# Moving the units of places 0 to 60 forward, one query column ahead of the first row, and the state loads one block later

## The chip, the cores and the metric

The program runs on one core of one Trainium2 chip. The metric is device time in microseconds (us) of one execution, as the median over runs. Engines are called as in the profile: PE (TensorE), PEld (its weight loads), DVE (VectorE), ACT (ScalarE), POOL (GpSimd) and SP (SyncE, which here only issues DMAs).

## What is computed

One layer of a decoder for 512 prompt tokens and 64 sample tokens (8 sequences of 8), all in float32. What matters here, with D = 1024:

```python
h = modulate(rmsnorm(x, norm1), sh1, sc1)           # sh, sc, g: silu(c) @ w_ada + b_ada, in six parts
proj = h @ w_in                                     # columns: u | xb | yb | gate logits (2 D)
z = einsum(causal_means(u) - u, pool_mix) * pool_scale
xc = causal_conv4(xb)                               # state_conv ahead of the sample tokens
r, i = sigmoid(xc @ w_rg), sigmoid(xc @ w_ig)       # per head
a = exp(-8 * r * softplus(-lru_lambda))
hs = scan(h_t = a_t * h_(t-1) + sqrt(1 - a^2) * i * xc)
mix = (sigmoid(gate_a) * (z @ w_branch_a) + sigmoid(gate_b) * ((hs * gelu(yb)) @ w_branch_b)) @ w_out
x = x + g1 * mix
h = modulate(rmsnorm(x, norm2), sh2, sc2)
q = h @ w_q                                         # 8 heads, two halves of 128
# per head: top 16 of 128 keys in either half, top 16 of the 256 sums of two: 16 expert rows of 16384
w = softmax(best) * gelu(h . expert_u[idx])
y = x + g2 * sum(w * expert_v[idx])                 # then a last rmsnorm
```

Each token gathers 8 x 16 = 128 rows of expert_u and expert_v. The two tables are laid side by side in memory, so that one row of 8 KB holds both.

## The kernel before

The tokens are laid on 5 tiles: tile 0 holds the 64 sample tokens (two of their heads' halves on the 128 partitions), tiles 1 to 4 hold 128 prompt tokens each. For all that comes ahead of the expert rows they form two **groups**: group 0 is tiles 0 and 1 (192 columns of tokens), group 1 is tiles 2 to 4 (384 columns). Group 0 goes through the whole layer first, in the part of the program called `start`. Then the gather of expert rows begins, and the work of group 1 is done piece by piece between the rows.

**Places.** One gathered row step is 128 tokens x 8 KB = 1 MB, one expert per token. Two steps make a place. There are 288 places: 32 of tile 0 and 64 of each other tile, so tile 1 starts at place 32 and tile 2 at place 96. In a place:

- POOL issues two indirect DMAs (L639) into the row buffers. There are 8 row buffers (NROW), so the DMAs of a place wait until the rows of four places earlier are summed.
- DVE takes the dot product of each row's first half with the token (L1428).
- ACT takes the gelu of it (L995), multiplies it by the softmax weight (L997), and scales the row's second half (L1003).
- PE transposes the scaled row and adds it into the bank v_sum (`sum_pair`, L828; 8 matmuls per row).

How many sums a place has is set by `mode`. A place in neither list is "lone": two rows scaled by ACT, two sums on PE. A place in PAIRS has its second row added to the first by DVE (L1439), and one sum. In the range FOURS two places share one sum, with three additions on DVE. So these lists move work between PE, ACT and DVE.

**Units.** A unit is a piece of the other work: one column block of a matrix product (8 matmuls of 128 x 128 weights over 384 tokens; `xb`, `u`, `yb`, `mg`, `ba`, `bb`, `out`, `q`, all in `columns`, L740), a convolution (`conv`, DVE), the recurrence's gates (`rgig`, L754), its `tanh`, `exp` and `root` on ACT (the last two in `exp_rates`, L953, and `root_rates`, L962), the recurrence itself (`lru`, DVE, L1239 to L1262), the pooling (`pool`, DVE) and its product (`mix`, L767), the norm and scale of a group (`square`, ACT L888; `norm`, DVE L1164; `scale0` and `scale1`, DVE L1172; `shift0` and `shift1`, ACT L901), and the choice of experts of a quarter of the heads of a tile in six units: `keytop` (scores on PE, L804; top 8 on DVE, L1343), `keyrest`, `pairtop` (L1378 to L1381), `pairrest`, `number`, `index`. A unit is named by its kind and number, for the choice by tile and quarter (in the diff `choice_units(1, 2)` is quarter 2 of tile 1).

**The order is written out by hand.** `schedule()` fills a list of units per place: with `lay` (units and the place of each), with the table BY_PLACE, and with `pack`, which spreads units by the loads of a table, from a given place on. `staggered` then writes for each place: fetch, dots, weights and scalings of its two rows; the reads (on DVE and ACT) of the units that were made in the place before; the makes (on PE) of this place's units; then PE's sums. Each engine runs its own part of this one list in order, so that whatever an engine waits for holds all that stands behind it.

**Weights.** `weight_blocks` lists the weight blocks in the order of their first use. SP issues their loads in that order (`load_weights`, L594). Before the gather the blocks lie in the 8 row buffers, 1 MB each (t_uv_rows); from the query columns of group 0 on there are 3 buffers of 512 KB for columns (t_weights) and one small buffer for keys, gate and mix weights (in t_tok). A load waits for the last product that used its buffer, and the loads behind it on SP wait too. Blocks 0 to 3 and 4 to 7 are the weights of the first two quads of the modulation (L690); block 8 is the first block of w_in. Behind block 7 SP issues the three loads of the sample tokens' state (L604 to L606).

At the end of a tile, `final` reads the tile's sums on DVE (L1449 to L1453 for tile 0), and PE's first sum of the next tile waits for that.

## Time and profile before

| | |
|---|---|
| device time, median of 3 runs | 1887.1 us (1886.61 to 1889.54) |
| profiled execution | 1889.55 us, of which the span in the profile is 1887.7 us |
| TensorE clock granted, mean of the span | 0.837 |
| busy: PE, PEld | 1460.1 us (77%), 1159.3 us (61%) |
| busy: DVE, ACT, POOL | 1244.3 us (66%), 1093.2 us (58%), 703.7 us (37%) |
| moved by DMA | 730.15 MB, 387 GB/s over the span |
| of it expert rows (software queue) | 604.02 MB, 77.6% of the time of 16 DMA engines |
| POOL's fetches waiting for PE's sums | 731.6 us in all |

The page shows an average over stages that have different limits: until about 267 us group 0 is computed, then the rows come, and until about 860 us the work of group 1 lies between them. A busy share of the whole span says little here; the stretches do. Waits of POOL for PE's sums are no loss by themselves, as long as enough rows are under way for the DMA engines.

### The profile page before, as it was taken

What the parts mean: (1) busy time and instruction counts of PE and PEld (TensorE: products, weight loads), DVE (VectorE), ACT (ScalarE), POOL (GpSimd) and SP (SyncE); (2) the same over time, 40 slices, a digit from 0 to 9 for tenths busy, and PEclk for the clock granted to TensorE, in tenths of its full rate; (3) what the DMA queues carried; (4) which work ended last, traced back from release to release, by engine and by line L of the source; (5) the groups of instructions that cost most, each with busy time, mean ns of one, the idle gap of its engine ahead of it and who ended that gap; (6) DMA issues with size and microseconds to landing.
All of it is one profiled execution on the core that took longest, in us unless ns stands there. A gap on an engine that the chain in (4) does not pass through costs nothing.

```text
span 1887.7 us, 21495 instructions
## 1 busy us (share of the span) xinstructions
PE 1460.1 (77%) x7596; PEld 1159.3 (61%) x7596; DVE 1244.3 (66%) x2846; ACT 1093.2 (58%) x2079; POOL 703.7 (37%) x582
## 2 busy tenths in 40 slices
PE   5899988999999999889776666566666566666676
PEld 4799977667666555566565555455555456555555
DVE  3550247978888788757766676776666677666544
ACT  2511037646895432366666676676767667667665
POOL 0000023333334345434444455444444444345562
PEclk8999988999999999979998676776766776666766
DMA  9876559999999999999999999999999999999995
GB/s 387 341 269 212 200 211 417 417 394 365 418 385 409 418 413 419 418 359 415 420 419 421 420 421 421 421 419 420 417 421 417 421 416 405 420 422 421 420 421 218
DMA packets 121307, 730.15 MB, mean 387 GB/s; under 512 B 13552, under 2 KB 18160, under 8 KB 44784
## 3 DMA queue, kind: packets, MB, share of 16 engines
q0 software_dynamic: 82944, 604.02, 77.6%
q1 hardware_dynamic: 37104, 123.70, 17.2%
q8 instruction: 60, 0.98, 0.2%
q10 hardware_dynamic: 1152, 1.07, 0.2%
q14 instruction: 47, 0.39, 0.1%
HBM read 725.68 MB, written 3.06 MB: 386 GB/s over the span
## 4 chain that ended last, share of the span: by engine, by line
DMA 38%; PE 37%; DVE 12%; ACT 7%; issue 2%; POOL 2%; SPq 0%; DVEq 0%; POOLq 0%; ACTq 0%
DMA t_uv_rows<-in_expert_uv,t_arena 31%; PE bank L740 25%; PE v_sum L828 10%; DMA t_uv_rows<-in_expert_uv,t_idx 5%; DVE t_uv_rows L1428 5%; ACT t_uv_rows L1003 4%; POOL t_uv_rows L639 2%; DMA t_weights<-in_w_in 1%; ACT t_wts L997 1%; DMA t_uv_rows<-in_w_ada 1%; DVE t_uv_rows L1439 1%; PE bank L767 1%; ACT t_gelus L995 1%; PE bank L690 1%; ACT L995 0%
## 5 line engine op out<-in xcount | busy, mean ns | idle before, releaser
L828 PE MATMUL v_sum<-t_ident,t_uv_rows 128*128 128x128 f32 x4168 | 721.0, 338 | 373.4 <-ACT t_uv_rows L1003 353.3
L828 PEld LDWEIGHTS v_sum<-t_ident,t_uv_rows 128*128 128x128 f32 x4168 | 618.7, 176 | 488.5 <-ACT t_uv_rows L1003 441.4
L1428 DVE CUSTOM_DVE_ANT_0 t_uv_rows<-t_uv_rows,t_arena 128x1024 f32<-128x1024 f32 x384 | 468.3, 1226 | 324.1 <-DMA t_uv_rows<-in_expert_uv,t_arena 317.7
L639 POOL DMA_INDIRECT t_uv_rows<-in_expert_uv,t_arena x384 | 463.0, 1206 | 521.1 <-PE v_sum L828 478.6
L1003 ACT ACTIVATE t_uv_rows<-t_uv_rows,t_wts 128x1024 f32<-128x1024 f32 x521 | 598.6, 1149 | 17.0
L740 PE MATMUL bank<-t_arena,t_weights 128*128 128x384 f32 (+1 forms) x1536 | 482.2, 470 | 17.0 <-ACT t_arena L901 8.3
L639 POOL DMA_INDIRECT t_uv_rows<-in_expert_uv,t_idx x192 | 240.1, 1250 | 630.9 <-DVEq L1417 267.6
L740 PEld LDWEIGHTS bank<-t_arena,t_weights 128*128 128x128 f32 x1536 | 287.9, 196 | 176.9 <-issue 20.6
L995 ACT ACTIVATE t_gelus<-t_dots 128x1 f32<-128x1 f32 x576 | 114.0, 198 | 463.6 <-DVE t_dots L1428 462.3
L1428 DVE CUSTOM_DVE_ANT_0 t_uv_rows<-t_uv_rows,t_tok 128x1024 f32<-128x1024 f32 x192 | 230.2, 1223 | 70.6 <-DMA t_uv_rows<-in_expert_uv,t_idx 67.7
L740 PE MATMUL bank<-t_arena,t_uv_rows 128*128 128x192 f32 x1024 | 171.8, 331 | 3.5 <-DVEq L1179 2.6
L740 PEld LDWEIGHTS bank<-t_arena,t_uv_rows 128*128 128x128 f32 x1024 | 170.6, 194 | 4.6 <-issue 4.6
L997 ACT ACTIVATE t_wts<-t_gelus,t_arena 128x1 f32<-128x1 f32 x384 | 113.1, 295 | 12.4
L1439 DVE SCALAR_TENSOR_TENSOR t_uv_rows<-t_uv_rows,t_wts 128x1024 f32<-128x1024 f32 x55 | 70.6, 1283 | 12.9 <-ACT t_wts L997 11.2
L997 ACT ACTIVATE t_wts<-t_gelus,t_gsm 128x1 f32<-128x1 f32 x192 | 56.6, 295 | 6.2
L1308 DVE SCALAR_TENSOR_TENSOR t_arena<-t_arena,bank 128x192 f32<-128x192 f32 (+1 forms) x16 | 7.3, 454 | 65.4 <-PE bank L740 65.2
L1428 DVE DVE_READ_ACCUMULATOR2_ANT t_dots<- 128x1 f32 x576 | 47.3, 82 | 0.0
L931 ACT ACTIVATE t_arena<-bank,t_vecs 128x192 f32<-128x192 f32 (+1 forms) x32 | 16.0, 498 | 52.9 <-PE bank L740 52.8
L888 ACT ACTIVATE t_arena<-t_tok 128x192 f32<-128x192 f32 x16 | 5.1, 358 | 65.0 <-DVE t_tok L1319 61.4
L690 PE MATMUL bank<-t_uv_rows,t_silu_c 128*32 128x256 f32 x384 | 25.2, 418 | 17.5 <-DMA t_uv_rows<-in_w_ada 17.5
L995 ACT ACT_TABLE_LOAD x27 | 34.6, 1283 | 0.5
L690 PEld LDWEIGHTS bank<-t_uv_rows,t_silu_c 128*32 128x32 f32 x384 | 13.3, 119 | 27.3 <-issue 21.4
(195 smaller groups left out, 853.4 us busy)
## 6 DMA issues: line engine op xcount, KB each, us to landing
t_uv_rows<-in_w_ada SPq DMA_DIRECT2D x20, 1024.0 KB, 7.2
t_uv_rows<-in_w_in SPq DMA_DIRECT2D x20, 1024.0 KB, 9.8
t_weights<-in_w_in SPq DMA_DIRECT2D x40, 512.0 KB, 8.6
t_weights<-in_w_q SPq DMA_DIRECT2D x32, 512.0 KB, 7.8
t_uv_rows<-in_expert_uv,t_arena POOLq DMA_INDIRECT x384, 14.6
t_tok<-in_keys_t SPq DMA_DIRECT2D x20, 256.0 KB
t_uv_rows<-in_w_ada SPq DMA_DIRECT2D x8, 512.0 KB, 16.3
t_uv_rows<-in_w_branch_a SPq DMA_DIRECT2D x4, 1024.0 KB, 4.8
```

The lines of the kernel that those rows point to most:

```text
L639: pool.indirect_dma_start(out=row(r), out_offset=None, in_=A["expert_uv"], in_offset=bass.IndirectOffsetOnAxis(ap=idx_of(t)[:, n:n + 1], a ...
L690: ins = nc.tensor.matmul(bank[32 * q:32 * q + 32, 0:WB], silu_c[:, k, :], four[q][:, k, :], start=k == 0, stop=k == KT - 1, tile_position= ...
L740: ins = nc.tensor.matmul(bank[:, 0:n], w[:, k, :], src[:, k, :], start=k == 0, stop=k == KT - 1)
L767: ins = nc.tensor.matmul(bank[:, 0:n], w[:, k, j * P:(j + 1) * P], pooled[:, 2 * q + k, :], start=k == 0, stop=k == 1)
L828: ins = nc.tensor.matmul(v_sum[:, k * P:(k + 1) * P], v[:, k * P:(k + 1) * P], ident[:, :], is_transpose=True, start=r == of_tile[0] and k ...
L931: nc.scalar.activation(dst, bank[:, 0:n], ACT.Tanh, scale=0.5, bias=vec(("b_gate_a", "b_gate_b")[c // 8])[:, c % 8:c % 8 + 1]).then_inc(ta ...
L995: nc.scalar.activation(gelus[:, col(r)], dots[:, col(r)], ACT.Gelu_apprx_tanh).then_inc(gelu_done, 1)
L997: nc.scalar.activation(wts[:, col(r)], gelus[:, col(r)], ACT.Copy, scale=gsm_of(t)[:, n:n + 1]).then_inc(weight_done, 1)
L1003: nc.scalar.activation(v, v, ACT.Copy, scale=wts[:, col(r)]).then_inc(scaled_done, 1)
L1308: V.scalar_tensor_tensor(out=ga[:, c, :], in0=ga[:, c, :], scalar=1.0, in1=bank[:, 0:n], op0=ALU.add, op1=ALU.mult).then_inc(taken[kind], 1)
L1428: V.tensor_tensor_reduce(out=u, in0=u, in1=h2_rows(t), scale=1.0, scalar=0.0, op0=ALU.mult, op1=ALU.add, accum_out=dots[:, col(r)]).then_i ...
L1439: V.scalar_tensor_tensor(out=v, in0=v, scalar=wts[:, col(r + 1)], in1=row(r)[:, D:], op0=ALU.mult, op1=ALU.add).then_inc(added, 1)
```

## The change

It moves entries of the hand-written order, and one constant of SP's program:

- The sixteen query columns of group 0: column 8 goes into `start`, ahead of the first rows, and the others move up by one.
- The norm and scale of group 1 start one place earlier, and `scale1` and both shifts are put into place 5. The eight xb columns and the first six u columns stand one in each place from 6 to 19; `pack` put them from place 8 on, with none in place 16.
- The choice of experts of tiles 0 (quarters 2 and 3) and 1 and the units of BY_PLACE stand one or two places earlier; `lru1` has place 33 to itself, u6 and u7 move from places 35 and 36 to 34 and 35, place 45 has no unit, and from place 46 on the units stand where they stood.
- PAIRS now has places 7 to 13 (9 to 16 before), so place 16 gets a sum of its own; FOURS ends at place 80, so places 80 and 81 are lone.
- The three state loads are issued behind weight block 8 instead of block 7.

```diff
--- before.py
+++ after.py
@@ -40,7 +40,7 @@
 PAIRS_OF = tuple(8 * n for n in TILE_STEPS)
 PAIR0 = tuple(8 * n for n in STEP0)
 
-PAIRS, FOURS = (*range(9, 17), *range(47, 58)), (58, 82)
+PAIRS, FOURS = (*range(7, 14), *range(47, 58)), (58, 80)
 
 
 def mode(p):
@@ -108,9 +108,9 @@
     return [(kind, g, which) for kind in ("norm", "scale0", "scale1", "shift0", "shift1")]
 
 
-BY_PLACE = {23: "yb4 conv0", 24: "yb5 conv1 conv2", 25: "yb6 conv3", 26: "rgig0", 27: "yb7 conv4", 28: "rgig1", 29: "tanh0 conv5 yb0",
-            30: "exp0 conv6 conv7 yb1", 31: "root0 yb2", 32: "lru0 rgig2", 33: "yb3", 34: "rgig3", 35: "lru1 u6", 36: "tanh1 u7",
-            37: "exp1 mg0", 38: "root1 mg1", 39: "lru2 mg2", 40: "mg3", 41: "lru3 mg4", 42: "mg5", 43: "pool0 mg6", 44: "pool1", 45: "pool2 mg7",
+BY_PLACE = {21: "yb4 conv0", 22: "yb5 conv1 conv2", 23: "yb6 conv3", 24: "rgig0", 25: "yb7 conv4", 26: "rgig1", 27: "tanh0 conv5 yb0",
+            28: "exp0 conv6 conv7 yb1", 29: "root0 yb2", 30: "lru0 rgig2", 31: "yb3", 32: "rgig3", 33: "lru1", 34: "tanh1 u6", 35: "exp1 u7",
+            36: "root1 mg0", 37: "lru2 mg1", 38: "mg2", 39: "lru3 mg3", 40: "mg4", 41: "pool0 mg5", 42: "mg6", 43: "pool1", 44: "pool2 mg7",
             46: "pool3", 47: "mix0 mg8", 48: "mg9", 49: "mix1 mg10", 50: "mg11", 51: "mix2", 52: "mg12", 53: "mix3 mg13", 54: "mg14",
             55: "mg15", **{56 + n: f"ba{n}" for n in range(8)}, **{64 + n: f"bb{n}" for n in range(8)}, **{72 + n: f"out{n} square{n + 1}" for n in range(8)},
             80: "norm1", 81: "scale01", 82: "scale11 shift01 shift11", 83: "q0", 84: "q1", 85: "q2", 86: "q3", 89: "q4", 91: "q5", 93: "q6", 94: "q7"}
@@ -238,24 +238,25 @@
 
     queries = query_units(0)
     key, *rest = choice_units(0, 0)
-    start += [[u] for u in queries[:4] + [("tok", 0, 0), key, queries[4], rest[0], rest[1], queries[5], rest[2], rest[3], queries[6], rest[4], queries[7], ("modT", 0, 3)]]
+    start += [[u] for u in queries[:4] + [("tok", 0, 0), key, queries[4], rest[0], rest[1], queries[5], rest[2], rest[3], queries[6], rest[4], queries[7], ("modT", 0, 3), queries[8]]]
     s = staggered(start, lambda n, after: [])
 
     pairs = [(t, j) for t in range(TILES) for j in range(PAIRS_OF[t])]
     places = [[] for _ in pairs]
-    lay([("tok", 1, 0)] + queries[8:], places, 0, 0, 1, 1, 2, 2, 3, 3, 4)
-    lay([("square", 1, 0)] + norm_units(1, 0), places, 3, 4, 5, 6, 6, 7)
+    lay([("tok", 1, 0)] + queries[9:], places, 0, 0, 0, 1, 1, 2, 2, 3)
+    lay([("square", 1, 0)] + norm_units(1, 0), places, 2, 3, 4, 5, 5, 5)
     lay(choice_units(0, 1), places, 0, 0, 1, 2, 2, 3)
-    lay(choice_units(0, 2), places, 5, 6, 7, 8, 8, 9)
-    lay(choice_units(0, 3), places, 10, 11, 12, 13, 13, 14)
+    lay(choice_units(0, 2), places, 4, 6, 6, 7, 7, 8)
+    lay(choice_units(0, 3), places, 9, 10, 10, 11, 11, 12)
     for y in range(4):
-        lay(choice_units(1, y)[:2], places, 16 + 2 * y, 17 + 2 * y)
-    lay(choice_units(1, 0)[2:], places, 25, 26, 27, 28)
-    lay(choice_units(1, 1)[2:], places, 31, 33, 34, 37)
+        lay(choice_units(1, y)[:2], places, 14 + 2 * y, 15 + 2 * y)
+    lay(choice_units(1, 0)[2:], places, 23, 24, 25, 26)
+    lay(choice_units(1, 1)[2:], places, 31, 32, 35, 38)
     lay(choice_units(1, 2)[2:], places, 47, 49, 51, 53)
     lay(choice_units(1, 3)[2:], places, 55, 57, 59, 61)
 
-    pack(mixer_units(1), places, 8)
+    for n, unit in enumerate(mixer_units(1)):
+        places[6 + n].append(unit)
     for n, names in BY_PLACE.items():
         places[n] += [unit_of(name) for name in names.split()]
     queries = query_units(1)
@@ -600,7 +601,7 @@
                 load_weights(n)
                 if n == 3:
                     sp.dma_start(cols("x", 0), A["x_t0"]).then_inc(x_in[0], 16)
-                if n == 7:
+                if n == 8:
                     sp.dma_start(state_pool, A["state_pool_t"]).then_inc(state_in, 16)
                     sp.dma_start(state_conv, A["state_conv_t"]).then_inc(state_in, 16)
                     sp.dma_start(state_lru, A["state_lru_t"]).then_inc(state_in, 16)
```

Three places of the order show it (each row is an operation with its tiles, its partitions x elements, and how many stand in a row).

On PE, the scores of tile 1's first two key quarters (L804) among the column products (L740) and the row sums (L828), in places 16 to 18 before:

```order
L804 MATMUL bank<-t_tok,t_arena 128x128 x4
L828 MATMUL v_sum<-t_ident,t_uv_rows 128x128 x8
L740 MATMUL bank<-t_arena,t_weights 128x384 x8
L828 MATMUL v_sum<-t_ident,t_uv_rows 128x128 x16
L804 MATMUL bank<-t_tok,t_arena 128x128 x4
L740 MATMUL bank<-t_arena,t_weights 128x384 x8
L828 MATMUL v_sum<-t_ident,t_uv_rows 128x128 x16
```

and in places 14 to 16 of the changed kernel, whose lines stand one further down:

```order
L805 MATMUL bank<-t_tok,t_arena 128x128 x4
L741 MATMUL bank<-t_arena,t_weights 128x384 x8
L829 MATMUL v_sum<-t_ident,t_uv_rows 128x128 x16
L741 MATMUL bank<-t_arena,t_weights 128x384 x8
L829 MATMUL v_sum<-t_ident,t_uv_rows 128x128 x16
L805 MATMUL bank<-t_tok,t_arena 128x128 x4
L741 MATMUL bank<-t_arena,t_weights 128x384 x8
L829 MATMUL v_sum<-t_ident,t_uv_rows 128x128 x16
```

Between two sets of scores there stood one row sum, one column and two sums; now there are two columns and four sums.

On SP, the loads around the second quad's weights at the program's start, before:

```order
L594 DMA t_uv_rows<-in_w_ada 128x1024 x4
L604 DMA t_tok<-in_state_pool_t 128x960
L605 DMA t_tok<-in_state_conv_t 128x192
L606 DMA t_tok<-in_state_lru_t 128x64
L594 DMA t_uv_rows<-in_w_in 128x2x1024 x2
```

and now:

```order
L595 DMA t_uv_rows<-in_w_ada 128x1024 x4
L595 DMA t_uv_rows<-in_w_in 128x2x1024
L605 DMA t_tok<-in_state_pool_t 128x960
L606 DMA t_tok<-in_state_conv_t 128x192
L607 DMA t_tok<-in_state_lru_t 128x64
L595 DMA t_uv_rows<-in_w_in 128x2x1024
```

The first block of w_in, whose load waits for a buffer, now stands ahead of the state.

On DVE, what stands ahead of the first recurrence of group 1 (place 32), behind the dots of place 31, before:

```order
L1449 COPY t_tok<-v_sum 128x512
L1450 TENSOR_TENSOR t_tok<-t_tok,v_sum 128x512
L1452 TENSOR_TENSOR t_tok<-t_tok,t_mod_t 128x512
L1453 TENSOR_TENSOR t_tok<-t_tok 128x512
L1378 TENSOR_TENSOR t_choice<-t_choice 128x512
L1380 MAX t_choice<-t_choice 128x8 x2
L1381 MAX_INDEX t_choice<-t_choice 128x8 x2
L1428 ISA t_uv_rows,t_dots<-t_uv_rows,t_tok 128x1024
L1428 ISA t_dots 128x1
L1428 ISA t_uv_rows,t_dots<-t_uv_rows,t_tok 128x1024
L1428 ISA t_dots 128x1
L1239 TENSOR_TENSOR t_arena<-t_arena 128x768
```

and now, behind the dots of place 29 (the recurrence is made in place 30):

```order
L1429 ISA t_uv_rows,t_dots<-t_uv_rows,t_tok 128x1024
L1429 ISA t_dots 128x1
L1429 ISA t_uv_rows,t_dots<-t_uv_rows,t_tok 128x1024
L1429 ISA t_dots 128x1
L1240 TENSOR_TENSOR t_arena<-t_arena 128x768
L1241 SCALAR_TENSOR_TENSOR t_arena<-t_arena 128x768
```

The end of tile 0 (L1449 to L1453) and the choice unit `pairtop` (L1378 to L1381) stood ahead of the recurrence; now they come behind it, and only a place's dots are left between.

## Rows read from the trace of the kernel before

**Rows 1.** Busy time by stretch (us from the start: length, busy time of each engine with its instructions, clock granted to PE, DMA share, GB/s).

```profile
388.00:474.00 86.00, 82.43 (x393) 57.35 (x392) 70.07 (x216) 49.62 (x96) 26.85 (x24) 0.98 0.97 375
...
520.00:582.00 62.00, 62.00 (x299) 43.24 (x298) 50.47 (x81) 52.30 (x91) 21.87 (x20) 1.00 0.99 387
...
582.00:817.00 235.00, 212.64 (x796) 133.09 (x795) 197.58 (x312) 91.43 (x216) 107.66 (x76) 0.97 1.02 417
```

**Rows 2.** Timeline of PE, 270 to 430: start, length, instructions [idle before, releaser].

```profile
277.20 1.97 PE L828 MATMUL v_sum<-t_ident,t_uv_rows 128*128 128x128 f32 x8 [4.97 <-ACT t_uv_rows L1003]
...
338.80 1.91 PE L828 MATMUL v_sum<-t_ident,t_uv_rows 128*128 128x128 f32 x16
...
393.37 1.16 PE L804 MATMUL bank<-t_tok,t_arena 128*128 128x128 f32 x8 [0.94 <-DMA t_tok<-in_keys_t]
397.16 7.12 PE L740 MATMUL bank<-t_arena,t_weights 128*128 128x384 f32 x16 [2.63 <-DMA t_weights<-in_w_in]
...
427.49 1.06 PE L804 MATMUL bank<-t_tok,t_arena 128*128 128x128 f32 x8
```

**Rows 3.** Timeline of PE, 500 to 590.

```profile
508.66 1.09 PE L828 MATMUL v_sum<-t_ident,t_uv_rows 128*128 128x128 f32 x8 [2.30 <-ACT t_uv_rows L1003]
...
511.19 5.33 PE L740 MATMUL bank<-t_arena,t_weights 128*128 128x384 f32 x16
...
518.10 5.33 PE L740 MATMUL bank<-t_arena,t_weights 128*128 128x384 f32 x16
...
583.77 2.75 PE L767 MATMUL bank<-t_arena,t_tok 128*128 128x384 f32 x8
```

**Rows 4.** Timeline of DVE and ACT, 420 to 546.

```profile
428.58 0.89 DVE L1343 MAX8 t_choice<-bank 128x8 f32<-128x128 f32 x4 [4.48 <-PE bank L804]
...
492.45 1.28 ACT L962 ACT_TABLE_LOAD   x1
492.51 0.69 DVE L1449 COPY t_tok<-v_sum 128x512 f32<-128x512 f32 x1 [2.98 <-PE v_sum L828]
...
493.74 1.58 ACT L962 ACTIVATE t_arena<-t_arena 128x768 f32<-128x768 f32 x2
...
522.61 1.22 DVE L1428 CUSTOM_DVE_ANT_0 t_uv_rows<-t_uv_rows,t_tok 128x1024 f32<-128x1024 f32 x1
...
524.90 1.95 DVE L1229 SCALAR_TENSOR_TENSOR t_arena<-t_arena 128x768 f32<-128x768 f32 x2
...
544.26 0.96 DVE L1239 TENSOR_TENSOR t_arena<-t_arena 128x768 f32<-128x768 f32 x1 [6.71 <-ACT t_arena L962]
```

**Rows 5.** Start of the program: timeline of SP and PE, and the load issued (KB, us to landing).

```profile
11.55 1.51 SPq L604 DMA_DIRECT2D t_tok<-in_state_pool_t  x1
...
20.51 0.91 SPq L594 DMA_DIRECT2D t_uv_rows<-in_w_in  x2
...
28.37 2.43 PE L690 MATMUL bank<-t_uv_rows,t_silu_c 128*32 128x256 f32 x32 [3.25 <-DMA t_uv_rows<-in_w_ada]
...
35.22 12.94 PE L740 MATMUL bank<-t_arena,t_uv_rows 128*128 128x192 f32 x64 [2.65 <-DVEq L1179]
...
t_tok<-in_state_pool_t SPq DMA_DIRECT2D x1, 480.0 KB, 16.0
```

**Rows 6.** Timeline of ACT and DVE, 304 to 340.

```profile
306.76 3.41 ACT L888 ACTIVATE t_arena<-t_arena 128x384 f32<-128x384 f32 x8
...
318.87 2.55 DVE L1164 RECIPROCAL t_arena<-t_arena 128x384 f32<-128x384 f32 x1
...
327.55 1.75 DVE L1172 TENSOR_TENSOR t_arena<-t_arena 128x1536 f32<-128x1536 f32 x1
...
335.38 2.49 ACT L901 ACTIVATE t_arena<-t_arena,t_mod_t,t_coef 128x384 f32<-128x384 f32 x4
```

**Rows 7.** Timeline of DVE, 786 to 824.

```profile
801.15 2.61 DVE L1439 SCALAR_TENSOR_TENSOR t_uv_rows<-t_uv_rows,t_wts 128x1024 f32<-128x1024 f32 x2 [0.21 <-ACT t_wts L997]
```

**Rows 8.** The row buffers' instructions on POOL, 380 to 520: the rows' landing.

```profile
DMA to landing us min/median/max: 5.5/9.6/14.8
```

## Prediction

> **What bounds the kernel now.** I read three views in turn. Busy time by stretch first: the gather of expert rows runs from about 267 us to the end, and where it is the limit the DMA engines move 417 GB/s; in 388 to 474 us they move 375 and in 520 to 582 us 387, while PE is busy for 82.4 of 86 us in the one and all of the other [rows 1]. So (417-375)/417 x 86 = 8.7 and (417-387)/417 x 62 = 4.5, together 13.2 us of DMA time, are lost in those two stretches, and the 235 us behind them run at 417 again: what is won ahead of 582 us is kept to the end, and what is not won there is nowhere else in this change.
>
> The timeline of PE second. The first column product over group 1 ends at 338.8 (place 8); from there PE has hardly a gap. The two that show are in one place: scores 0.94 late for their keys, and the column behind them 2.63 for its weights, after which it takes 7.12 instead of 5.33 [rows 2]. Later one gap of 2.30 waits for ACT's scaled row [rows 3]. A column with the sums of its place takes 518.10 - 511.19 = 6.91 us [rows 3]; a column starts its successor 5.16 after itself, so two sums are 1.75 and a place with one sum takes 6.04.
>
> The timeline of DVE third. In place 23 it stands 4.48 for PE's scores, in place 32 2.98 for the sums of tile 0, and otherwise has no idle time over 0.5 us until place 37's dots at 522.61; at 544.26 it waits 6.71 for ACT's square roots [rows 4]. So from place 23 to 36 two engines are full at once, and a gain on PE is worth only what DVE lets through.
>
> **The change part by part, against the times of the profiled execution** (1889.55 us, 2.45 over the median of the runs; differences carry over).
>
> *State loads behind block 8.* The last loads of the second quad's weights end PE's wait of 3.25 at 28.37, and all that follows to the first column at 35.22 hangs on it [rows 5]. The three state loads were issued at 11.55, beside those weights; now SP issues them behind block 8, which waits for the first quad and goes out at 20.51 [rows 5]. 480 KB and, by the shapes of the order's rows, 96 and 32 KB make 0.62 MB; at 417 GB/s that is 1.5 us. Bounds 0 and 3.25; taken 1.5. Block 8 itself leaves SP where it did; block 9 stands behind the three loads now, which would cost up to 1.5 if a column waited for it, but PE runs eight columns, 12.94, without a gap from 35.22 on [rows 5]. DVE needs the state behind the first column, 35.22 - 28.37 = 6.9 after PE's restart, and is not held. **-1.5**, and everything to the gather's start follows PE, so it is kept.
>
> *Query column 8 ahead of the first row.* 16 matmuls move to where PE stood 4.97 for the first scaled row [rows 2]: nothing, and if that cover were gone half a column, 2.8. The other query columns move up by one, so two blocks (1.05 MB, 2.5 us) are loaded ahead of the rows of place 3.
>
> *Norm and scale of group 1.* The squares followed the rows of place 4 and now those of place 3. A place with two query columns moves 3.15 MB, 7.5 us at 417 GB/s, so they start 7.5 - 2.5 = 5.0 earlier than 306.76, at 301.8. From there to the reciprocal 12.1, from it to the end of the second product 10.4, both as before [rows 6]. The two groups of four shifts, split by a place's rows before, are now back to back: 2 x 2.49 = 5.0. The first column then ends at 301.8 + 12.1 + 10.4 + 5.0 + 0.65 (its last matmul, 5.16 / 8) = 330, 8.8 earlier than 338.8 and two places sooner.
>
> *Columns, keys and weights to place 22.* From the column's end PE does now: sums 1.75, seven places of one sum 42.3, six of two sums 41.5, five sets of scores (0.6 for the set of half the tokens, my estimate, and 4 x 0.89: 427.49 to DVE's start at 428.58, less 0.2 for the signal) 4.2: the fourth set of tile 1 ends at 419.7, against 428.4. The stall of [rows 2] goes: a key load waits for the scores two places ahead, and the weights behind it on SP's queue with it; between two sets of scores there are now two columns and four sums (13.8 us) where a bare place 16 and one column left 8. Late next is DVE.
>
> *Places 21 to 34.* DVE was held by those scores at 428.58 and is now at 419.9. PE's column u6 started at 511.19, 82.6 later, held by DVE through ACT (the 2.30). Up to it DVE now has one more pair of dots, 2.3 [rows 4]. The 2.98 for tile 0's sums goes, since they come before DVE does. In its place stands a new wait: the place with the first roots leaves DVE only its dots, and the recurrence behind them needs ACT's square root. That is at least 0 (before, it was hidden) and at most the 6.71 seen at the second root. By the old clock: the dots ahead of it ended at 492.51 - 2.98 = 489.53, the next pair takes 524.90 - 522.61 = 2.29, to 491.82, and the first of the two square roots ends at 493.74 + 0.79 = 494.53 [rows 4]: 2.7, which I take. 82.6 + 2.3 - 3.0 + 2.7 = 84.6: u6 starts at 504.5, 6.7 earlier; one more place is still to be summed, 1.75: 4.9.
>
> ACT's part in that wait begins with a table switch: 492.45 to 493.74, the next activation right behind it [rows 4]. ScalarE: Activation LUTs of the Trainium skill (What ACT_TABLE_LOAD costs) has 2.66 us a switch, half of it a drain, of which these rows show nothing.
>
> *Places 34 to 46.* Work on PE is the same, but the second roots come with ACT behind: rows, number's and rates' exponentials now under one table, rows, roots. Dots of 38 then wait for ACT's rows; 0 to 6.71, taken 2.7 since one switch to the exponential and back (2 x 1.28) is spared. By the page's 2.66 it would be 5.3 spared, the wait gone and the sum 2.7 better. The product behind the pools started at 583.77 [rows 3] and now starts 4.9 - 2.7 = 2.2 earlier: **-2.2**.
>
> *Places 80 and 81 alone instead of in fours.* Three additions leave DVE, 2.61 for the last two [rows 7], ahead of the second norm's scale; but dots there wait for rows. 0 to 2.6; **-0.5**. PE gains three sums (2.6) beside a wait. Place 16 leaves the pairs: one more sum, counted above.
>
> Sum: -1.5 - 2.2 - 0.5 = -4.2, **1882.9 us**; the profiled execution would be 1885.4.
>
> **The rivals.** *DVE does not bind.* Then PE alone counts from 419.7: a sum, 18 columns, four half columns and 26 sums end at 570, 13.7 earlier; with 1.5 and 0.5, and the 13.2 of lost DMA time as a cap, 1872. For it: the DMA engines have the room. Against: DVE's full row of places. 0.12.
>
> *All is given back.* The first root's wait is 6.7 instead of 2.7: -4.2 + 4.0, 1886.9. The rows carry it: ACT is late for DVE once already [rows 4]. The Trainium skill's Perfetto Trace Analysis (Identifying the Most-Contended Engine) asks to work on that engine, here DMA, which this change does not shorten; by that rule nothing moves, though 375 against 417 GB/s shows two stretches in which DMA is not it. 0.30.
>
> *Slower: the first column holds the gather.* In place 6 it waits for the last shift, and the sums of that place, which release rows for place 10, stand behind it on PE; before, they were free two places ahead of it. The requests come up to 6.9 later. A row takes 5.5 at the least from request to landing [rows 8]; if what is in flight runs out first, the stretch to 388 us, where DMA has no room, loses it for good, and the middle's 2.2 is lost with it: -1.5 - 0.5 + 6.9, 1892. It decides once the last landed row is older than the sums, about 331 us; by the rate the requested rows and weights last to about 333. 0.10.
>
> **How the numbers follow.** A measurement of this kernel tells about 0.2%, 3.8 us, from no change. My forecast has 0.48, and its own spread (the unknown waits, 0 to 6.7 each) leaves 0.08 of that inside 3.8. Faster: 0.40 + 0.12 = 0.52; same 0.08 + 0.30 = 0.38; slower 0.10. The range goes from 1876, short of the first rival, to 1888.5, past the second.
>
> **What would show it.** Right: PE's second quad and the gather 1.5 earlier; no wait of columns for weights near place 18; the first column done near 328 (330 less 1.5); a DVE wait on ACT's square root of about 3 ahead of the first recurrence; the rate in the stretch of the query, pool and gelu columns above 375. Wrong: rows of places 10 and 11 landing late with DMA idle near 330; the mix product not earlier by about 3.7 in all; a new wait of PE for rows past place 47.

## The result and the profile after

The changed kernel takes 1891.4 us against 1889.3 us of the kernel before, medians of 12 runs of each side by side. The two medians alone are 2.1 us apart (a quotient of 1.0011); the ratio on record for these runs is 1.0021 (95% interval 1.0013 to 1.0029), which is 4 us. Run again later the kernel gave 1.0031 (1.0018 to 1.0044), 6 us. So it is slower by 0.1 to 0.3%, some 2 to 6 us, where 4.2 less was forecast.

Busy time by stretch of the changed kernel, with the columns of [rows 1]:

```profile
300.00:340.00 40.00, 29.96 (x153) 22.09 (x153) 29.75 (x70) 30.39 (x57) 11.14 (x11) 0.83 0.89 357
...
388.00:474.00 86.00, 86.00 (x422) 60.51 (x421) 70.14 (x210) 51.20 (x99) 29.24 (x28) 1.00 1.00 398
474.00:520.00 46.00, 39.85 (x186) 27.56 (x185) 40.97 (x80) 36.61 (x66) 17.19 (x14) 0.93 0.97 391
...
520.00:582.00 62.00, 61.92 (x296) 42.82 (x295) 47.94 (x81) 50.07 (x87) 21.68 (x19) 1.00 0.98 373
582.00:817.00 235.00, 218.57 (x839) 138.68 (x837) 192.30 (x308) 92.75 (x217) 109.33 (x78) 0.97 1.02 419
```

The same view of the kernel before, in two stretches that are not in [rows 1]:

```profile
300.00:340.00 40.00, 31.71 (x176) 25.16 (x175) 30.12 (x67) 31.96 (x61) 13.73 (x11) 0.87 1.02 418
...
474.00:520.00 46.00, 43.19 (x208) 29.73 (x207) 40.77 (x84) 38.14 (x64) 15.71 (x14) 1.00 1.02 417
```

From 388 to 474 us the rate rose from 375 to 398 GB/s and PE has no idle time left: the stall of [rows 2] is gone, as forecast. In DMA time that is 86 x 23 / 417 = 4.7 us. But 300 to 340 lost what had been full (418 to 357: 40 x 61 / 418 = 5.8 us of DMA time), 474 to 520 lost 2.9 (417 to 391), 520 to 582 lost 2.1 (387 to 373): 10.8 lost for 4.7 won.

Timeline of PE in the changed kernel, the rows that answer to [rows 2] and [rows 3]:

```profile
288.28 5.46 PE L741 MATMUL bank<-t_arena,t_weights 128*128 128x192 f32 x16 [4.03 <-ACT t_tok L985]
...
327.81 7.34 PE L741 MATMUL bank<-t_arena,t_weights 128*128 128x384 f32 x16 [7.40 <-ACT t_arena L902]
334.99 1.91 PE L829 MATMUL v_sum<-t_ident,t_uv_rows 128*128 128x128 f32 x16
...
423.91 1.06 PE L805 MATMUL bank<-t_tok,t_arena 128*128 128x128 f32 x8
...
506.70 3.67 PE L829 MATMUL v_sum<-t_ident,t_uv_rows 128*128 128x128 f32 x16 [4.30 <-ACT t_uv_rows L1004]
510.17 6.55 PE L741 MATMUL bank<-t_arena,t_weights 128*128 128x384 f32 x16
...
585.75 1.09 PE L829 MATMUL v_sum<-t_ident,t_uv_rows 128*128 128x128 f32 x8 [1.30 <-ACT t_uv_rows L1004]
...
589.35 3.64 PE L768 MATMUL bank<-t_arena,t_tok 128*128 128x384 f32 x8
```

The sums behind the first column, which the prediction takes as its end, start at 334.99, only 3.8 ahead of 338.80. The 4.97 ahead of the first row's sums is gone, but four waits are new or larger than what stood there: 4.03 for a product bank that still holds tokens, 7.40 for the first column's input, 4.30 for the rows of place 33, 1.30 for those of place 45. The mix product starts at 589.35, 5.6 later than the 583.77 of before.

Timeline of POOL around 320, of the kernel before and then of the changed one (a fetch at 322.54 and one at 336.30 are the first of place 10):

```profile
322.54 1.47 POOL L639 DMA_INDIRECT t_uv_rows<-in_expert_uv,t_idx  x1 [0.30 <-issue]
```

```profile
320.69 0.93 POOL L640 DMA_INDIRECT t_uv_rows<-in_expert_uv,t_idx  x1 [1.54 <-PE v_sum L829]
336.30 0.95 POOL L640 DMA_INDIRECT t_uv_rows<-in_expert_uv,t_idx  x1 [14.68 <-PE v_sum L829]
```

For 14.68 us no row was asked for; POOL's wait is for sums of place 6, which stood behind the first column on PE. Place 10 was thus asked for 13.8 later than before.

From the squares to the reciprocal, in the kernel before: PE's product of the squares, and DVE's first read of it.

```profile
309.34 5.32 PE L714 MATMUL bank<-t_arena,t_ones 128*128 128x384 f32 x16
...
314.70 0.56 DVE L1154 TENSOR_SCALAR t_arena<-bank 128x384 f32<-128x384 f32 x1 [3.10 <-PE bank L714]
```

Timeline of ACT, PE and DVE in the changed kernel, what answers to these rows and to [rows 6], and what lies between:

```profile
301.24 3.41 ACT L889 ACTIVATE t_arena<-t_arena 128x384 f32<-128x384 f32 x8
304.66 1.28 ACT L990 ACT_TABLE_LOAD   x1
...
305.16 5.32 PE L715 MATMUL bank<-t_arena,t_ones 128*128 128x384 f32 x16
...
306.19 1.28 ACT L996 ACT_TABLE_LOAD   x1
...
310.52 0.56 DVE L1155 TENSOR_SCALAR t_arena<-bank 128x384 f32<-128x384 f32 x1 [4.90 <-PE bank L715]
311.22 0.69 DVE L1413 TENSOR_TENSOR t_arena<-t_arena 128x512 f32<-128x512 f32 x1
...
313.60 0.18 DVE L1423 TENSOR_TENSOR t_gsm<-t_arena 128x16 f32<-128x16 f32 x1
...
316.11 2.55 DVE L1165 RECIPROCAL t_arena<-t_arena 128x384 f32<-128x384 f32 x1
...
324.79 1.75 DVE L1173 TENSOR_TENSOR t_arena<-t_arena 128x1536 f32<-128x1536 f32 x1
...
326.98 4.88 ACT L902 ACTIVATE t_arena<-t_arena,t_mod_t,t_coef 128x384 f32<-128x384 f32 x8
```

The squares start at 301.24, against 301.8 less the 1.5 of the start in the prediction. The reciprocal comes 14.9 behind them instead of 12.1. Of the 2.8, 1.3 lie ahead of PE's product, which starts 3.9 behind the squares' start instead of 2.6, and 1.4 behind DVE's read of it, where 2.6 of a choice unit's work now stand (311.22 to 313.78) and a wait of 1.0 for rows is gone. Behind the squares ACT also does the softmax exponential of that choice unit with two table loads; but those end at 307.47, while DVE waits for PE's product until 310.52, so they do not hold this chain.

### The profile page after: what moved, and what is told of

The parts are those of the page before. It is cut to its first block, busy times and chain, and to the rows that moved or that the text cites. A ratio compares the mean times of both kernels' runs of the same rounds, so it can differ in the third digit from the quotient of the medians.

```text
span 1891.8 us, 21552 instructions
## 1 busy us (share of the span) xinstructions
PE 1459.9 (77%) x7628; PEld 1161.0 (61%) x7628; DVE 1238.8 (65%) x2842; ACT 1094.1 (58%) x2081; POOL 707.9 (37%) x582
## 4 chain that ended last, share of the span: by engine, by line
DMA 37%; PE 33%; DVE 17%; ACT 8%; issue 3%; POOL 2%; SPq 0%; DVEq 0%; POOLq 0%; ACTq 0%
DMA t_uv_rows<-in_expert_uv,t_arena 30%; PE bank L741 21%; PE v_sum L829 9%; DVE t_uv_rows L1429 7%; DMA t_uv_rows<-in_expert_uv,t_idx 5%; ACT t_uv_rows L1004 4%; POOL t_uv_rows L640 2%; DVE t_uv_rows L1440 1%; ACT t_wts L998 1%; DMA t_uv_rows<-in_w_ada 1%; PE bank L768 1%; ACT t_gelus L996 1%; DVE t_arena L1214 1%; DVE t_choice L1414 1%; PE bank L691 1%
## 5 line engine op out<-in xcount | busy, mean ns | idle before, releaser
L1429 DVE CUSTOM_DVE_ANT_0 t_uv_rows<-t_uv_rows,t_arena 128x1024 f32<-128x1024 f32 x384 | 468.3, 1226 | 324.0 <-DMA t_uv_rows<-in_expert_uv,t_arena 317.9
L640 POOL DMA_INDIRECT t_uv_rows<-in_expert_uv,t_arena x384 | 468.4, 1220 | 516.7 <-PE v_sum L829 477.4
L1440 DVE SCALAR_TENSOR_TENSOR t_uv_rows<-t_uv_rows,t_wts 128x1024 f32<-128x1024 f32 x51 | 65.4, 1282 | 11.4 <-ACT t_wts L998 10.0
L934 ACT ACTIVATE t_arena<-bank 128x192 f32<-128x192 f32 (+1 forms) x32 | 12.6, 401 | 32.4 <-PE bank L741 32.4
```

Source lines behind the costliest of these rows:

```text
L640: pool.indirect_dma_start(out=row(r), out_offset=None, in_=A["expert_uv"], in_offset=bass.IndirectOffsetOnAxis(ap=idx_of(t)[:, n:n + 1], a ...
L1429: V.tensor_tensor_reduce(out=u, in0=u, in1=h2_rows(t), scale=1.0, scalar=0.0, op0=ALU.mult, op1=ALU.add, accum_out=dots[:, col(r)]).then_i ...
L1440: V.scalar_tensor_tensor(out=v, in0=v, scalar=wts[:, col(r + 1)], in1=row(r)[:, D:], op0=ALU.mult, op1=ALU.add).then_inc(added, 1)
```

## The experiments

One account holds for all of them. PE is busy almost throughout from the first fetch of expert rows to the mix product, so that stretch is PE's busy time plus its idle time. Busy time of the engines over just this stretch, one row each of the kernel before, the changed kernel, and the last experiment:

```profile
267.08:583.77 316.69, 294.67 (x1448) 213.02 (x1447) 252.65 (x602) 216.45 (x400) 112.69 (x100) 0.96 0.99 398
```

```profile
265.84:589.35 323.51, 298.37 (x1457) 215.01 (x1455) 251.01 (x600) 214.89 (x399) 113.58 (x101) 0.96 0.98 390
```

```profile
265.29:577.08 311.79, 291.49 (x1456) 210.69 (x1455) 250.89 (x601) 217.06 (x401) 114.88 (x100) 0.98 1.00 404
```

The first number behind the span is the length, the next PE's busy time; idle is the difference. The last number tells the same from the side of the DMA engines: against 417 GB/s, 14.4, 20.9 and 9.7 us of DMA time are lost in the three. What lies behind the mix product takes 1300.7 to 1305.8 us in the 14 profiled executions, so its start tells a kernel's time to some 2.5 us either way. Each row is one execution, whose time lies 0.2 to 4.7 us from its kernel's median (column_behind's the most, and below it); 2 or 3 us between two rows can be chance. In this table, ratios are to the kernel before on the same chip, with 95% intervals:

| kernel | ratio | first fetch to mix | PE idle | PE busy |
|---|---|---|---|---|
| before | 1 | 316.7 | 22.0 | 294.7 |
| changed | 1.0021 (1.0013 to 1.0029) | 323.5 | 25.1 | 298.4 |
| after_again: changed | 1.0031 (1.0018 to 1.0044) | 322.0 | 24.2 | 297.8 |
| state_alone | 1.0004 (0.9992 to 1.0016) | 315.9 | 21.2 | 294.7 |
| queries_back | 1.0028 (1.0018 to 1.0038) | 322.2 | 25.1 | 297.1 |
| column_behind | 1.0014 (1.0004 to 1.0025) | 319.7 | 22.9 | 296.8 |
| middle_back | 1.0002 (0.9992 to 1.0012) | 315.5 | 21.6 | 293.9 |
| both_back | 0.9987 (0.9975 to 1.0000) | 315.6 | 20.8 | 294.8 |
| early_back | 1.0005 (0.9995 to 1.0015) | 319.0 | 22.9 | 296.1 |
| columns_early | 1.0026 (1.0016 to 1.0036) | 323.2 | 26.3 | 296.9 |
| lru0_later | 1.0052 (1.0034 to 1.0069) | 324.0 | 28.2 | 295.8 |
| lru0_column | 1.0040 (1.0026 to 1.0054) | 324.5 | 28.1 | 296.4 |
| both_spread | 0.9985 (0.9975 to 0.9994) | 316.8 | 19.8 | 297.0 |
| both_number | 0.9980 (0.9970 to 0.9990) | 311.8 | 20.3 | 291.5 |

**state_alone**: the kernel before, with `if n == 8` for `if n == 7`.

> The kernel before with nothing but the three state loads behind block 8. By the prediction: PE's wait for the second quad's weights (3.25 at 28.37) shrinks by 1.5 and the first fetch of expert rows comes 1.5 earlier than 267.1; time 1.5 below the kernel before. By the rival read from the changed kernel (its second quad started 0.6 earlier and its first column not earlier at all, the rest of its 1.3 being the granted clock): the fetch comes 0 to 0.6 earlier and the time does not move by more than 0.6.

PE's wait for the second quad fell from 3.25 to 2.12 and the first column of the program started at 33.77 instead of 35.22, 1.45 earlier. The first fetch came at 264.66 for 267.08, 2.4 earlier. The time was 1.0004 of before, with 1.5 less (0.9992) and 0 both inside the interval. Of the 13 kernels with the later loads, 8 traces start that column between 33.0 and 34.1, 2 at 34.5 and 34.8, and 3 not earlier than before: the changed kernel's two and early_back, where the second quad's products took 3.25 to 3.64 instead of 1.93 to 2.81. The term is likely real, and smaller than these timings can tell.

**queries_back**: the query columns where they were.

```diff
-... ("modT", 0, 3), queries[8]]]
+... ("modT", 0, 3)]]
-    lay([("tok", 1, 0)] + queries[9:], places, 0, 0, 0, 1, 1, 2, 2, 3)
+    lay([("tok", 1, 0)] + queries[8:], places, 0, 0, 1, 1, 2, 2, 3, 3, 4)
```

> The changed kernel with the query columns back where they were (column 8 in place 0, the others one later); norm, columns and the middle as in the changed kernel. Theory A: the wait of 4.0 on PE at 288.3 for ACT's copy of the tokens (a product bank that is taken too late because six products now lie between) goes, the squares still start near 301, the first column ends 2 to 4 earlier than 335.0 and the time falls by 1.5 to 4. Theory B: that wait lies beside other work, and the columns put back take PE's time ahead of the norm instead: first column within 1 of 335.0, time within 1 of the changed kernel.

Theory B, as to the time: 1.0028 lies beside the changed kernel's 1.0021 and 1.0031. The wait of 4.03 went, but 4.93 came back ahead of the first row's sum (where column 8 had been), and the wait before the first column grew from 7.40 to 8.27: PE's idle time stayed at 25.1. The sums behind the first column start at 332.57, more than the 1 from 335.0 that theory B allowed, but 1.95 of these 2.4 are an earlier first fetch (263.89).

**column_behind**: the first column in place 7, behind the sums of place 6.

```diff
-        places[6 + n].append(unit)
+        places[max(6 + n, 7)].append(unit)
```

> The changed kernel with its first column of group 1 in place 7 instead of 6 (two columns in place 7, all else as it was). Theory 1, held sums: the rows of place 10 were requested at 336.3 instead of 322.5 because the sums of place 6 stood behind that column; now they are requested by 329, the rate from 300 to 340 us goes from 357 to over 395 GB/s, and the time falls by 4 to 6. Theory 2, PE bound: PE is the limit from 335 to 590, so what is won is the two sums that now fill its wait of 7.4, 1.75, and the time falls by 1 to 2 although the rate in 300 to 340 recovers. Theory 3, late dots: the rows of place 6 are late by DVE's norm work (their dots at 322.5 instead of 315.4), the request stays after 331 and the time moves by less than 1.

The sums were what held the rows: place 10 was asked for at 326.28, and the stretch was nearly full again, as the busy time by stretch shows:

```profile
300.00:340.00 40.00, 32.27 (x161) 23.91 (x160) 29.83 (x65) 30.37 (x56) 13.32 (x12) 0.87 1.01 412
```

But 1.0014 against the 1.0021 and 1.0031 of the changed kernel is 1.3 to 3.2 us, with intervals that overlap: short of theory 1's 4 to 6 and near theory 2, though these timings do not part the two cleanly. The 5.8 us of DMA time were not a loss of 5.8 us; that PE was the limit behind them is the likely reason, and is not shown by itself.

**middle_back**: the table and the choice of tile 1 back to their places of before from 21 to 46.

```diff
-BY_PLACE = {21: "yb4 conv0", 22: "yb5 conv1 conv2", 23: "yb6 conv3", 24: "rgig0", 25: "yb7 conv4", ...
+BY_PLACE = {23: "yb4 conv0", 24: "yb5 conv1 conv2", 25: "yb6 conv3", 26: "rgig0", 27: "yb7 conv4", ...
-    lay(choice_units(1, 0)[2:], places, 23, 24, 25, 26)
-    lay(choice_units(1, 1)[2:], places, 31, 32, 35, 38)
+    lay(choice_units(1, 0)[2:], places, 25, 26, 27, 28)
+    lay(choice_units(1, 1)[2:], places, 31, 33, 34, 37)
```

> The changed kernel with the units of places 21 to 46 (the table and the choice of tile 1's second quarter and the rest of its first) back where they stood before; norm, columns to u5 and keys stay early. By the prediction the early middle is worth 2.2, so this is 2 slower than the changed kernel. PE bound: the work of PE to the mix product is the same wherever it lies, and the wait of 4.3 that PE has at 506.7 for rows that stand behind the recurrence on DVE shrinks to the 2.3 of before: the mix product starts 1 to 3 earlier than 589.35 and the time falls by 1 to 3.

The loss was gone (1.0002), against the prediction's sign. The mix product started 6.5 to 8 earlier against the first fetch than in the two traces of the changed kernel, more than the 1 to 3 expected; but some 3 of that lie ahead of the first column (66.3 from the first fetch to the sums behind it, for 69.2 and 69.3), where the two kernels are the same, so that 3.5 to 5.2 are left for the middle. In this trace the largest wait of PE from 420 to 590 is 3.0 instead of 4.3:

```profile
PE v_sum L829 <- ACT t_uv_rows L1004: 6.1, 5, 3.0
```

**after_again** and **both_back**: the changed kernel unedited, and the last two edits together.

> The changed kernel once more, beside the next three on the same chip: 1.5 to 5 slower than the kernel before, the first column of group 1 ends 3 to 5 earlier against the first fetch than in the kernel before, and the mix product starts 4 to 7 later against it.

> The changed kernel with the first column in place 7 and with places 21 to 46 as they were before. If the two losses are separate, 3 to 6 below the changed kernel, that is 0 to 2 below the kernel before. If the sums held at place 6 only cost what PE's later wait would cost anyway (PE bound), it is as the one with the old middle alone, within 1 of the kernel before.

The changed kernel repeated its loss, a little beyond what was expected (5.8 us between the medians; against the first fetch the first column 2.4 earlier and the mix product 5.3 later). both_back lies 8 us below it and 2.2 below the kernel before, which is the reading of two separate losses, and somewhat more than it had. With the old middle the column's place gains 0.0015 (1.0002 to 0.9987), with the new one 0.0007 to 0.0017; the middle gains 0.0027 with the column in place 7 and 0.0019 to 0.0029 with it in 6. So on these four kernels the two losses add up: some 4 to 5 us for the middle, some 1 to 3 for the held sums, the second not clear of noise in any one pair.

**early_back**: the edit of queries_back, and the early part as before.

```diff
-PAIRS, FOURS = (*range(7, 14), *range(47, 58)), (58, 80)
+PAIRS, FOURS = (*range(9, 16), *range(47, 58)), (58, 80)
-    lay([("square", 1, 0)] + norm_units(1, 0), places, 2, 3, 4, 5, 5, 5)
+    lay([("square", 1, 0)] + norm_units(1, 0), places, 3, 4, 5, 6, 6, 7)
-    lay(choice_units(0, 2), places, 4, 6, 6, 7, 7, 8)
-    lay(choice_units(0, 3), places, 9, 10, 10, 11, 11, 12)
+    lay(choice_units(0, 2), places, 5, 6, 7, 8, 8, 9)
+    lay(choice_units(0, 3), places, 10, 11, 12, 13, 13, 14)
-        places[6 + n].append(unit)
+        places[8 + n - (n > 7)].append(unit)
```

> The changed kernel with queries, norm, columns and pairs of places 0 to 16 as before (the eighth column and the first u column share place 15), and with the new places 21 to 46. If the new middle is itself the loss (DVE's work of places 29 to 33 packed ahead of a place without a column, where PE idles 4.3), it is 2 to 5 slower than the kernel before. If the loss comes from the held rows at place 6 alone, it is within 1 of the kernel before, or faster by up to 2.

It fell between the two expectations: 1.0005, 1 us by the time with none inside the interval, with a wait of 4.06 at place 33 and 2.3 more from first fetch to mix than before. From the sums behind the first column to the mix product its trace takes 247.8 for 245.0 of the kernel before, of which 0.9 is the sum that place 16 now has of its own; the same stretch takes 246.5 in column_behind for 242.3 in both_back. So the new middle is longer in each of the three pairs of traces, but with the old early part by only 2 us, and less in the time: how its price hangs on the early part is open.

**columns_early**: ten columns one place forward, so that PE has one in place 33.

```diff
-... 33: "lru1", 34: "tanh1 u6", 35: "exp1 u7",
-            36: "root1 mg0", 37: "lru2 mg1", 38: "mg2", 39: "lru3 mg3", 40: "mg4", 41: "pool0 mg5", 42: "mg6", 43: "pool1", 44: "pool2 mg7",
+... 33: "lru1 u6", 34: "tanh1 u7", 35: "exp1 mg0",
+            36: "root1 mg1", 37: "lru2 mg2", 38: "mg3", 39: "lru3 mg4", 40: "mg5", 41: "pool0 mg6", 42: "mg7", 43: "pool1", 44: "pool2",
```

> The changed kernel with u6, u7 and the eight gate columns one place earlier (places 33 to 42), so that PE has a column in place 33 beside its wait of 4.3 for rows. PE bound: the mix product starts 3 to 4.5 earlier than in the changed kernel, and the time falls by 2 to 4. DVE bound: the rows of places 33 to 39 come when DVE lets them, the columns only lie earlier, and time and mix product stay within 1.

No gain (1.0026). The wait of 4.3 at 502 went, and the same wait stood at the end of the columns, by the timeline of PE:

```profile
579.18 1.09 PE L829 MATMUL v_sum<-t_ident,t_uv_rows 128*128 128x128 f32 x8 [0.97 <-ACT t_uv_rows L1004]
...
584.62 3.68 PE L829 MATMUL v_sum<-t_ident,t_uv_rows 128*128 128x128 f32 x16 [4.34 <-ACT t_uv_rows L1004]
```

A column put into one place leaves a bare one behind: the places without columns now stood together at the end (43 to 46), where the two sums take PE 1.75 and the two rows, 2.1 MB at 417 GB/s, take 5.0.

**lru0_later** and **lru0_column**: the first recurrence one place later, alone and with the edit of column_behind.

```diff
-30: "lru0 rgig2", 31: "yb3"
+30: "rgig2", 31: "lru0 yb3"
```

> The changed kernel with the first recurrence of group 1 in place 31 instead of 30, so that DVE has another place's dots and the end of tile 0 ahead of its wait for ACT's square root (3.3 in the changed kernel). Theory root: that wait is what makes the rows of place 33 late; it goes, PE's wait of 4.3 at 502 shrinks below 1.5 and its clock stays at 1.00 behind it (0.50 in the changed kernel, some 3 more), so the mix product starts 4 to 7 earlier against the first fetch (322 to 323.5 in the changed kernel) and the time falls by 3 to 6. Theory pile: it is DVE's sum of work (recurrence, end of tile 0, two choice units) ahead of the dots of place 33; PE's wait stays above 3 and the time within 1.5 of the changed kernel.

> The same, and the first column in place 7 as well. If the held sums of place 6 and the root's wait are the two separate losses of the changed kernel: 4 to 8 below the changed kernel and at or below the kernel before. If only one of them counts, as the better of the two alone.

Theory root fell: lru0_later was slower (1.0052), and with the column behind, where 4 to 8 less was expected, it stayed at 1.0040. In lru0_later the wait for the first square root went, and DVE waited for the end of tile 0 instead; PE's wait behind it grew to 8.83, and nothing else ran on it for most of 10 us. What DVE waited for from 420 to 600, and the busy time of 500 to 510:

```profile
DVE t_arena L1240 <- ACT t_arena L963: 8.0, 1, 8.0
DVE t_tok L1450 <- PE v_sum L829: 7.4, 1, 7.4
```

```profile
500.00:510.00 10.00, 1.31 (x6) 1.31 (x7) 9.50 (x21) 2.94 (x6) 0.94 (x1) 0.65 0.88 363
```

By these rows the recurrence had been filling DVE's wait for tile 0's sums. Theory pile has it that the rows of place 33 are late by all that DVE does between the dots of places 31 and 33 (recurrence, end of tile 0, two choice units). PE's wait stayed above 3, as it said, but the time was not within 1.5 of the changed kernel: it missed too, and the edit cost more than either theory had.

**both_spread**: both_back, with the query columns spread so that a bank is not wanted before it is free.

```diff
-    lay([("tok", 1, 0)] + queries[9:], places, 0, 0, 0, 1, 1, 2, 2, 3)
+    lay([("tok", 1, 0)] + queries[9:], places, 0, 0, 1, 1, 2, 2, 3, 3)
```

> The kernel with the column in place 7 and the old middle (1885.1, 0.13% below the kernel before), with the query columns 9 to 15 at one, two, two and two in places 0 to 3, so that six products no longer lie between the tokens' copy and its bank's next use. PE's wait of 4.0 near 284 goes. If it counts, the mix product starts 2 to 4 earlier against the first fetch (315.6) and the time falls by 1 to 3 more; if the norm of group 1, paced by the rows on ACT, sets the first column anyway, PE waits that much longer ahead of the column and nothing moves by more than 1.

The wait of 4.0 went, PE's idle time fell by 1.0, and the time moved by less than its interval (0.9987 to 0.9985). That is the second reading's time, but not its mechanism: PE does not wait longer ahead of the column (5.09 for 5.11); its busy time rose by 2.2 for the same 1456 matmuls instead. It is faster than the kernel before clear of noise.

**both_number**: the same, with the second quarter's later choice units earlier.

```diff
-    lay(choice_units(0, 1), places, 0, 0, 1, 2, 2, 3)
+    lay(choice_units(0, 1), places, 0, 0, 1, 1, 1, 2)
```

> The kernel with the column in place 7, the old middle and the spread queries (1884.35), with the choice units number and index of tile 0's second quarter one place earlier, so that their exponential's two table loads on ACT (2 x 1.28) and their 2.6 on DVE no longer lie between the squares of group 1 and the reciprocal. If they are what made the reciprocal late, it starts 2 to 3 earlier than 315.3 against the first fetch, the first column too, and the time falls by 1 to 3. If PE's product of the squares sets it (DVE waits 6.4 for it), the reciprocal moves by less than 1 and the time by less than 1.

The reciprocal of group 1, by the timeline of DVE, in both_spread and then in both_number:

```profile
315.33 2.55 DVE L1165 RECIPROCAL t_arena<-t_arena 128x384 f32<-128x384 f32 x1
```

```profile
312.07 2.55 DVE L1165 RECIPROCAL t_arena<-t_arena 128x384 f32<-128x384 f32 x1
```

With the first fetch at 264.90 and 265.29 that is 50.4 and 46.8 behind it: 3.6 earlier. Of these, 2.6 are DVE's choice work, which no longer stands between its read of PE's product and the reciprocal, and 1.1 the product itself, which starts 38.4 behind the fetch for 39.5. The table loads, now ahead of the squares, gave nothing that shows: the squares start 1.1 later. The mix product comes 5.0 earlier, and the rate from 300 to 340 is 417 GB/s. By the account of the stretch PE's idle time did not fall (19.8 to 20.3): the same 1456 matmuls took 5.5 us less, at a mean granted clock of 0.98 for 0.96. At 0.9980 (0.9970 to 0.9990), 3.4 us between the medians, this is the fastest kernel of the study; its step over both_spread is inside their intervals.

## Why the prediction was wrong

The sign was wrong, and one term of the sum carries most of it: **the first column, forecast 10.3 earlier (8.8, and 1.5 from the start), came 3.8 earlier.** Step by step:

- *Start, 1.5.* The first column of the program stood at 35.27, as before, in both traces of the changed kernel; state_alone's trace has it 1.45 earlier. The first fetch, which the term was meant for, came 1.2 and 0.9 earlier (265.84 and 266.15 for 267.08), so something near the term's size came there, though not through the first column; by what way is open, and the times cannot tell.
- *Squares.* Forecast 301.8 less 1.5, measured 301.24: 0.9 late, 0.3 of it from the first fetch.
- *Squares to reciprocal.* "12.1 as before" failed: 14.9. PE's product of the squares starts 1.3 later behind them, right behind a query column that PE still had to do, and 2.6 of choice work came on DVE between the product and the reciprocal, because the norm moved by one place and this unit did not. I had carried the interval over without asking which units now lie in it. both_number, which takes the choice work out, has the reciprocal 3.6 earlier.
- *Reciprocal to the second product.* Forecast 10.4; 324.79 + 1.75 - 316.11 = 10.4. Right.
- *Shifts and column.* Shifts 4.88 for 5.0, but the column ended 2.5 later than they allowed. PE had idled 7.40 and its clock had fallen: granted 0.50, the 1.2 GHz level, in 320 to 331, and the column took 7.34 instead of 5.33, which is 2.0; the other 0.5 is that a whole column of 5.33, begun behind the first shift, cannot end one matmul behind the last. The first two rows are of the changed kernel, the third is the kernel before, where the clock was low ahead of the first column too (0.65) and the column's first half took 3.59, where a half of one takes 2.74 at full clock:

```profile
320.00:331.00 11.00, 3.60 (x7) 1.86 (x7) 10.21 (x28) 7.11 (x13) 0.93 (x1) 0.50 1.01 421
...
507.00:512.00 5.00, 5.00 (x19) 4.15 (x18) 4.90 (x12) 4.87 (x11) 2.75 (x2) 0.50 0.92 352
```

```profile
320.00:331.00 11.00, 3.85 (x22) 3.54 (x22) 10.43 (x25) 5.05 (x10) 4.76 (x5) 0.65 1.02 417
```

- *Columns to place 20.* From the column's end to the end of the fourth scores 89.75 was forecast; 423.91 + 0.89 - 334.99 = 89.8. Right, and the stall went.
- *To u6.* 84.6 forecast from DVE's start; from 425.0 to 510.17 it is 85.2. The new wait for the first square root was 3.3 for 2.7. Right.
- *To the mix product.* 72.6 + 1.75 + 2.7 = 77.0 forecast, 79.2 measured. The 2.7 taken for late dots of place 38, for which the prediction gives bounds but no sum, did not come: no wait of PE shows between 510.17 and 585.75. DVE's wait for the second root stayed as it was (6.8 for 6.7). In its place the end without units lets PE wait for rows (1.30 and 0.80), and the clock took its part: 0.50 in 507 to 512, behind the wait of 4.30, so u6 took 6.55 instead of 5.33, and the last sums, behind the waits at the end, 1.92 instead of 1.09.
- *Places 80 and 81.* No run takes this part out by itself, so the 0.5 stays untested.

The mix product was thus forecast at 580.1 and came at 589.35: 6.5 of the 9.3 are the first column, 0.6 and 2.1 the two stretches behind it. The prediction had the new middle worth 2.2 behind a first column that leads by 8.8; behind one that leads by 2.6 (against the first fetch) middle_back shows that it costs some 4 us. Whether it would pay with the lead that was forecast, no run shows.

The rival on the other side, "the first column holds the gather", was given 0.10 and a time of 1892. Its mechanism came as described, with requests 13.8 later where it had up to 6.9, and 5.8 us of DMA time lost. But its price was wrong: with the column moved away the rate recovers and the time falls by only 1 to 3. That its time was met is partly chance; the larger part of the loss lies in the middle. Of the rival "all is given back", the wait on the first root was half of what it asked (3.3 of 6.7). The sum of the rival "DVE does not bind" comes to 570 only with two sums in each of 26 places, not with the 26 sums that it names.

The clock is the term I left out altogether: the sum takes it to stay as it was in the kernel before. The kernels derived from the changed one have 1456 or 1457 matmul records in the table's stretch, as it has, and their PE busy time runs from 291.5 to 297.1 against its 298.4 and 297.8.

What stays open: which of DVE's pieces between the dots of places 31 and 33 would have to move for the new middle to pay, and how far its loss can be split between DVE's packed work and the bare places at its end; neither was tried by itself.

## What to carry to other kernels

When a chain is moved by one step in a hand-written order, list what every engine on it now does between its links; an interval measured before holds only for the units that lay in it. Where one engine is the limit for hundreds of microseconds, keep an account of its busy and idle time over the whole stretch: it told at once that a stall removed in one place had come back in four others, while the rate of the single stretch from 300 to 340 put 5.8 us on a loss that was worth 1 to 3. Moving work forward also leaves a bare place behind, and that place has its own limit.

## What the runs showed of the hardware

A wait of PE can cost more than its length. After 4.30 idle at 502, with little work for 5 us, the granted clock was 0.50, and two sums and a column took 3.67 and 6.55, where 1.91 and 5.33 are usual, 3.0 us on top; after 2.30 idle at the same step of the kernel before it stayed at 1.00:

```profile
506.00:512.00 6.00, 3.19 (x21) 2.33 (x20) 5.90 (x17) 3.75 (x8) 1.84 (x3) 1.00 1.02 419
```

The length of the one wait does not decide it alone. In the changed kernel the clock had fallen behind waits of 2.12 and 0.51 too, as the second of these rows shows, where eight matmuls take 1.97 instead of 1.09:

```profile
316.84 1.09 PE L829 MATMUL v_sum<-t_ident,t_uv_rows 128*128 128x128 f32 x8 [2.12 <-ACT t_uv_rows L1004]
318.45 1.97 PE L829 MATMUL v_sum<-t_ident,t_uv_rows 128*128 128x128 f32 x8 [0.51 <-ACT t_uv_rows L1004]
```

A table load on ACT takes 1.28, and the next activation starts right behind it (304.66 and 306.19 in the changed kernel, with the first activation at 305.95).

And 5.8 us in which the DMA engines had no row to move, in a kernel that is limited by them for most of its span, went with a loss of only some 1 to 3 us: for the next 250 us PE was busy for all but 8 us.
